# Mixture-of-experts loop on TensorE: the first block of every expert outside the loop over its blocks

### Which function is being tuned?

```python
def moe(h, w_router, b_router, w_gate, b_gate, w_up, b_up, w_down, b_down):
    ...
    top_v, top_e = lax.top_k(logits, TOP_K)          # TOP_K = 4 of 32
    gates = jax.nn.softmax(top_v, axis=-1)
    ...
    def block_step(out, inp):
        toks, gw, e = inp
        xb = t[toks]
        a = jnp.minimum(xb @ w_gate[e] + b_gate[e], SWIGLU_LIMIT)
        b = jnp.clip(xb @ w_up[e] + b_up[e], -SWIGLU_LIMIT, SWIGLU_LIMIT)
        hid = a * jax.nn.sigmoid(SWIGLU_ALPHA * a) * (b + 1)
        y = hid @ w_down[e] + b_down[e]
        return out.at[toks].add((y * gw[:, None]).astype(out.dtype)), None
    ...
```

### What was edited?

In TensorE's program the first block of each expert stands by itself, and its further blocks are in a conditional that holds a loop of three turns (2 to 4), each turn with a condition of its own. This is the form that expert 0 had in the kernel before; it now holds for all 32 experts. The matmuls that are executed are the same, in the same order. The loop over groups holds six copies of a block's instructions in place of three. The other engines' programs aren't changed.

```diff
-            def blocks_of(before, last, first, group):
-
-                with pe.Fori(before, last) as done:
-                    block_of_rows(done + 1, first, group)
+            def further_blocks(before, last, first, group):
+
+                with pe.If(last > before + 1):
+                    with pe.Fori(2, SEQ // SLOT + 1) as k:
+                        with pe.If(last > before + (k - 1)):
+                            block_of_rows(before + k, first, group)
                 L.turn = None
...
             last = last_turn_of(0)
-            with pe.If(last > 1):
-                with pe.Fori(2, SEQ // SLOT + 1) as k:
-                    with pe.If(last > k - 1):
-                        block_of_rows(k, 0, 0)
-            L.turn = None
-            blocks_of(last, last_turn_of(1), 1, 0)
+            further_blocks(0, last, 0, 0)
+            before, last = last, last_turn_of(1)
+            block_of_rows(before + 1, 1, 0)
+            further_blocks(before, last, 1, 0)
             with pe.Fori(0, GROUPS) as g:
                 for n in range(PHASES):
-                    blocks_of(last_turn_of(g * PHASES + n + 1), last_turn_of(g * PHASES + n + 2), n + 2, g)
+                    before, last = last_turn_of(g * PHASES + n + 1), last_turn_of(g * PHASES + n + 2)
+                    block_of_rows(before + 1, n + 2, g)
+                    further_blocks(before, last, n + 2, g)
             n_more = pe.value_load(intab[0:1, 80:81], min_val=0, max_val=MAX_MORE)
```

### Where does the old version spend its time?

One profiled execution on the slowest core, in us unless ns is written; L12 is line 12 of the kernel. 1 busy time (PEld: TensorE's weight loads), 2 busy tenths in 40 slices (PEclk: granted clock), 3 DMA queues, 4 the chain that ended last, 5 costly groups with the idle time before them and its releaser, 6 DMA issues.

```text
span 1375.0 us, 24988 instructions
## 1 busy us (share of the span) xinstructions
PE 1247.9 (91%) x10197; PEld 554.7 (40%) x10198; DVE 402.0 (29%) x896; ACT 260.0 (19%) x501; POOL 121.2 (9%) x168
## 2 busy tenths in 40 slices
PE   5999898567998999999999889999889999999996
PEld 2445445456754334333333333333333433433432
DVE  1155369836766112111111111111111112111113
ACT  2421432336132111111111111100000100100102
POOL 0211460165300000000000000000000000000000
PEclk8999999758997999999999999999999999999998
DMA  9959111010687999999999999999999999989990
GB/s 355 384 183 332 33 60 46 4 35 4 240 326 306 425 426 425 428 427 427 427 427 427 428 427 427 428 427 426 427 428 428 427 427 428 428 343 428 427 412 31
DMA packets 48280, 458.63 MB, mean 334 GB/s; under 512 B 4432, under 2 KB 4832, under 8 KB 22880
## 3 DMA queue, kind: packets, MB, share of 16 engines
q1 hardware_dynamic: 48224, 457.81, 80.5%
HBM read 456.15 MB, written 1.05 MB: 333 GB/s over the span
## 4 chain that ended last, share of the span: by engine, by line
PE 49%; DMA 23%; DVE 2%; issue 0%; ACT 0%; POOL 0%; ACTq 0%; DVEq 0%; POOLq 0%
DMA arena<-in_w_up 23%; PE bank L1218 22%; PE bank L1246 13%; PE bank L1175 4%; PE bank L1166 3%; PE bank L1097 2%; PE bank L1227 1%; PE bank L1210 1%; PE bank L1239 1%; PE bank L1235 0%; PE bank L946 0%; PE bank L1052 0%; PE bank L1040 0%; PE bank L1108 0%; PE bank L1062 0%
## 5 line engine op out<-in xcount | busy, mean ns | idle before, releaser
L1218 PE MATMUL bank<-arena 128*64 128x512 f32 x2176 | 483.6, 595 | 43.1 <-DMA arena<-in_w_up 25.2
L1218 PEld LDWEIGHTS bank<-arena 128*64 128x64 f32 x2176 | 150.0, 136 | 357.8 <-issue 269.9
L1246 PE MATMUL bank<-arena 128*64 128x512 f32 x1088 | 239.2, 592 | 0.0
L2324 DVE TENSOR_SCALAR arena<-bank 128x512 f32<-128x512 f32 x34 | 23.6, 693 | 396.9 <-PE bank L1218 396.9
L1246 PEld LDWEIGHTS bank<-arena 128*64 128x64 f32 x1088 | 76.0, 136 | 140.5 <-issue 137.9
L715 PE MATMUL bank<-arena 128*128 128x512 f32 (+1 forms) x320 | 123.7, 540 | 0.0
L715 PEld LDWEIGHTS bank<-arena 128*128 128x128 f32 x320 | 60.7, 194 | 58.2 <-issue 55.3
L2255 DVE TENSOR_SCALAR arena<-arena 96x64 bf16<-96x64 f32 x35 | 8.8, 251 | 235.4 <-PE bank L1246 235.4
L1175 PE MATMUL bank<-arena 64*128 64x512 f32 x280 | 69.6, 614 | 0.8 <-ACT arena L1617 0.8
L1166 PE MATMUL bank<-arena 128*128 128x64 bf16 x1680 | 62.9, 198 | 1.1 <-DVE arena L2251 1.1
L1166 PEld LDWEIGHTS bank<-arena 128*128 128x128 bf16 x1680 | 63.0, 118 | 1.3 <-DVE arena L2251 1.2
(11 more groups left out here) (352 smaller groups left out, 1023.9 us busy)
## 6 DMA issues: line engine op xcount, KB each, us to landing
arena<-in_w_gate SPq DMA_DIRECT2D x64, 2048.0 KB, 32.4
arena<-in_w_up SPq DMA_DIRECT2D x64, 2048.0 KB, 29.6
arena<-in_w_down SPq DMA_DIRECT2D x64, 2048.0 KB, 31.3
arena<-in_w_ada SPq DMA_DIRECT2D x12, 2048.0 KB, 9.4
arena<-in_wfm SPq DMA_DIRECT2D x20, 512.0 KB, 3.5
arena<-in_wz SPq DMA_DIRECT2D x4, 1024.0 KB, 12.8
arena<-in_w_out SPq DMA_DIRECT2D x2, 2048.0 KB, 8.7
arena<-in_x SPq DMA_DIRECT2D x2, 1024.0 KB, 7.7
```

Source lines behind the costliest of these rows:

```text
L1218: last = mm(ps[m][64 * c_:64 * c_ + 64, :], xcT[:, k, :], w[:, k % 4, 512 * c_:512 * c_ + 512], start=False, stop=(k == KT - 1))
L1246: last = mm(ps[2][64 * c_:64 * c_ + 64, :], hidT[:, k % 4, 64 * (k // 4):64 * (k // 4) + 64], w[:, k % 4, 512 * c_:512 * c_ + 512], start= ...
L2324: v.tensor_scalar(hid[0], ps[0][:, :], LIMIT, None, ALU.min).then_inc(*L.mark("a"))
```

### What were the times without the change?

| what | value |
|---|---|
| median of 3 runs | 1376.79 us (1373.39 to 1385.91) |
| the profiled execution, its time / its span | 1376.79 us / 1375.0 us |
| TensorE matmuls busy | 1247.9 us, 91% of the span |
| blocks of rows executed (2176 matmuls of L1218, 64 a block) | 34 |
| DMA rate from 500 to 1200 us | 426 to 428 GB/s |
| granted TensorE clock from 450 to 1350 us | 1.00 |
| chain that ended last, by engine | PE 49%, DMA 23%, DVE 2% |

### What was predicted before the run?

The prediction took TensorE and the weight stream to share the limit, with TensorE alone behind the last weight wait. It added 11 us (5.9 for skips, 5.2 for taken loops) to 1376.8, giving 1388 us, range 1376 to 1408 us.

### Faster or slower?

The kernel now needs 5.7% more time.

The change made the kernel slower: 1459.35 us (1453.01 to 1462.27, 4 runs) against 1379.88 us (1373.39 to 1385.91, 4 runs), a ratio of 1.0571 with a 95% interval of 1.0506 to 1.0636. The profiled executions differ by as much: a span of 1454.5 us against 1375.0 us, 79.5 us more.

What follows compares the result with a forecast made beforehand.

Steps and rivals of the forecast that it cites:

- Boundaries between blocks cost nothing before, so nothing can be gained.: At the counted loop around an expert's only block: TensorE's matmuls follow without a gap, so removing the loop gains nothing.
- A skip costs 0.65 us behind each of 31 experts.: Skipped conditional loop behind 31 more experts: L1210 comes 0.65 us later than at an ordinary boundary, as behind expert 0.
- a cold pass: Expert 0's 0.48 us was a first pass through code; later skips hide behind queued matmuls, time stays about 1377 us.
- The likeliest sum of 11 us: Behind the last weight wait: nine skips, 5.9 us, plus two further blocks' taken loops at 2.6 us each, 5.2 us.
- Six copies in place of three could make every skip fetch its code anew, at 2 us each: 1399 us.: Group loop's body: every skip could fetch code anew; at 2 us each the eleven boundaries cost 22 us, 1399 us.
- Weight waits absorb the delay.: Where weights are late, TensorE's 43.1 us of DMA waits absorb the added skips; only eleven later block starts count.

### Why was the prediction wrong?

**The main cause.** With six copies of a block in the body of the group loop, TensorE's code no longer stayed at hand from one turn to the next. It was fetched again in every turn (140 instruction packets in the run against 44), and at each of the nine turns back TensorE stood still for 5.6 to 12.1 us, 97 us in all. With five copies in the same form, and two skips in each turn, the kernel took 1378.23 us against 1375.83 us before (ratio 1.0011, 0.9982 to 1.0040). With six copies that are all executed, and no skip, the fetches and a stall of 4.3 us at every turn back were there (1387.23 us against 1374.72). With three copies that are never executed, set between the untouched old loops, it took 1466.6 us against 1374.72; with the same three at the end of the body, 1375.5 us against 1375.83.

**"Boundaries between blocks cost nothing before, so nothing can be gained."** Right: in the kernel before, TensorE had 0.5 us of issue waits from 440 us to the end, and none of the kernels that were tried came out clearly below it.

**"A skip costs 0.65 us behind each of 31 experts."** This was wrong too, but it isn't what cost the time. The number was read from one place, the skip behind expert 0 in the kernel before (a gap of 0.48 us), and taken for the price of the form. In the changed kernel the same skip left no gap, and with five copies in the body the blocks followed each other every 25.82 to 25.85 us after the first pass, with skips as without. The forecast named the alternative, that the 0.48 us were a cold pass, and put it aside. The gaps of the first pass with five copies (4.07 and 3.68 us), which never came back, fit it; for the 0.48 us itself no run shows it. The likeliest sum of 11 us, from nine skips and two entered loops, has nothing to do with the 79 us that were measured; both further blocks (1117.15 and 1295.59 us) began without a gap.

**"Six copies in place of three could make every skip fetch its code anew, at 2 us each: 1399 us."** This is the step that failed. The mechanism was the right one, but the sum held nothing for it: it was kept for the upper end of the range, at 2 us that stood on no row, and set at the skips. Measured were 97.2 us at the nine turns back, while most skips stayed free or under 0.7 us. The price of one turn back was 11.4 us on average behind a skip, and 5.63 us in the one turn where the copy ahead had just been executed. With the same six copies and an eighth of the weight traffic the two were 6.1 us and, again in one turn, 3.60 us; with six executed copies and no skip a turn back cost 4.3 us. So a skip and a turn back that are both late, one behind the other, and a weight stream that slows each fetch, make up the 11 us. The instruction packets of the changed kernel at one such stall were recorded in the microseconds from 1024, from 1030 (two) and from 1038 us, and TensorE resumed at 1036.56; with an eighth of the weight traffic they came from 980, 983, 984 and 988 us, and it resumed at 989.84. The interval between the first and the next, about 6 us with the full traffic and 3 to 4 with an eighth, is the slower fetch. Which of these packets belongs to the skip and which to the turn back is argued from the order of the code; no run shows it.

**"Weight waits absorb the delay."** Right in kind: the 43.1 us of waits for weights fell to 0. But the stalls of 102.5 us were larger than that, and behind each turn back the clock was lower: the granted clock was 0.64 in the pause at 1025 us, and the next 64 gate and up matmuls took 16.08 us in place of 13.90. TensorE's busy time from the first expert on grew by 17.6 us (909.4 against 891.8). That term was missing.

**Where the limit lies.** A body of five copies was not fetched again after the first pass; six were, except where the last three stood together at the end and were never reached. The profile counts 164 matmuls and 164 weight loads a block. The Trainium skill, "Runtime: NRT & Kernel Launch", section "Instruction fetch mechanics", gives TensorE 2048 instructions of memory; as an estimate by that page of the Trainium skill, with some 20 control instructions a block beside the counted ones (an assumption), five copies make 1,740 and six 2,090. The limit that the runs show, between five and six, agrees. The same section of the Trainium skill also says that only two blocks are held and that a taken branch out of them must fetch. The trace disagrees: with three copies in the body, 984 matmuls and weight loads, the loop turned back between 600 and 1350 us without one packet on the instruction queue and without a gap. The measurement decides.

### What carries over to other kernels?

Before a loop's body is enlarged, count its instructions on that engine, those of skipped branches too, and look at the instruction queue in the profile page before and after: packets that grow with the turns of a loop mean that its code is fetched again. Put rarely executed code behind the executed part in one piece, or keep one copy of it in a loop as the kernel before did; the same three never executed copies cost nothing measurable at the end of the body (1375.5 against 1375.83 us) and 92 us (1466.6 - 1374.7) between the executed ones. A price read from a first pass through code isn't the price of later passes.

### What did the runs show of the hardware?

- TensorE ran a loop body of five block copies, two of them skipped in each turn, at least 1,640 instructions (5 x 328 matmul and weight-load records), without fetching again after the first pass: 48 instruction packets in the whole run. Six copies of the same form were fetched in every turn, with 140.
- Skips over a copy in that body of five cost TensorE nothing that shows: L1210 followed every 25.82 to 25.85 us (569.27, 595.09, 620.94, 646.77 us) with them as without.
- The stall of a fetch depends on the weight traffic: a turn back behind a skip took 10.73 to 12.10 us beside full traffic (416 GB/s in one of them), and 5.65 to 6.43 us when the weight pieces were an eighth (52 GB/s in one of them).
- In a pause of 11 us TensorE's granted clock was 0.64, and the next 64 matmuls took 16.08 us in place of 13.90.
